# Two heavy pairs at the start of block A, and light pairs of block B in transfers of 1 MB

**Profiler page.** The page is one execution under the profiler, slowest core; times in us unless marked ns, Lnnn a source line. Parts: engine busy times, 40 slices in busy tenths (PEclk is TensorE's granted clock), DMA queues, the critical chain, the costliest instruction groups (busy, mean ns, idle before and its releaser), DMA issues.

```text
span 852.2 us, 10265 instructions; the slowest of 8 cores (846.7 to 852.2 us)
## 1 busy us (share of the span) xinstructions
PE 801.6 (94%) x3952; PEld 473.1 (56%) x3952; DVE 355.8 (42%) x611; ACT 329.2 (39%) x532; POOL 105.6 (12%) x92
## 2 busy tenths in 40 slices
PE   3879999999999999999999999999999999999954
PEld 1546665555444555557666666676654545655411
DVE  2329343433634335474869755454221121111322
ACT  3326355423454432456677653444321021111211
POOL 0215334100000000000223526000000000000011
PEclk9998999999999999999999999999999999999998
DMA  8998999999999999989999999996999999999995
GB/s 259 328 322 281 321 339 315 335 324 326 328 329 326 331 326 331 331 274 342 316 335 325 328 318 273 311 307 248 313 343 330 346 339 336 340 327 341 337 343 184
DMA packets 63793, 270.70 MB, mean 318 GB/s; under 512 B 7104, under 2 KB 7680, under 8 KB 53248
## 3 DMA queue, kind: packets, MB, share of 16 engines
q1 hardware_dynamic: 62448, 267.79, 95.8%
q10 hardware_dynamic: 1296, 2.25, 1.0%
HBM read 268.96 MB, written 1.05 MB: 317 GB/s over the span
## 4 chain that ended last, share of the span: by engine, by line
PE 81%; DMA 11%; DVE 3%; ACT 2%; SPq 1%; issue 1%; DVEq 0%; ACTq 0%
PE light L659 23%; PE heavy L678 12%; PE heavy L679 11%; PE heavy L680 11%; PE heavy L659 6%; DMA raw_l<-w_out 5%; DMA raw_h<-w_in 4%; PE side L786 3%; PE side L754 3%; PE light L634 3%; PE side L709 3%; DMA raw_l<-w_in 2%; PE side L659 1%; PE side L774 1%; PE side L744 1%; DVE w_lo L1123 1%
## 5 line engine op out<-in xcount | busy, mean ns | idle before, releaser
L659 PE MATMUL light<-raw_l,xa 128*64 128x512 f32 x544 | 125.7, 604 | 14.7 <-DMA raw_l<-w_in 14.7
L678 PE MATMUL heavy<-x_hl,w_hi 128*128 128x512 f32 x256 | 103.8, 405 | 10.7 <-DVE w_lo L1123 10.7
L679 PE MATMUL heavy<-x_hl,w_hi 128*128 128x512 f32 x256 | 101.5, 397 | 0.0
L680 PE MATMUL heavy<-x_hl,w_lo 128*128 128x512 f32 x256 | 101.2, 395 | 0.0
L1123 DVE TENSOR_TENSOR w_lo<-raw_h,w_hi 128x1024 fp32r<-128x1024 f32 x64 | 83.3, 1302 | 35.2 <-ACT w_hi L866 33.7
L659 PEld LDWEIGHTS light<-raw_l,xa 128*64 128x64 f32 x544 | 37.1, 138 | 89.4 <-issue 72.0
L866 ACT CAST w_hi<-raw_h 128x1024 fp32r<-128x1024 f32 x64 | 66.8, 1043 | 51.2 <-DMA raw_h<-w_in 51.2
L678 PE MATMUL heavy<-x_short,w_hi 128*128 128x320 f32 x256 | 83.4, 326 | 0.7 <-DVE w_lo L1123 0.7
L680 PE MATMUL heavy<-x_short,w_lo 128*128 128x320 f32 x256 | 79.1, 309 | 0.0
L679 PE MATMUL heavy<-x_short,w_hi 128*128 128x320 f32 x256 | 79.0, 309 | 0.0
L678 PEld LDWEIGHTS heavy<-x_hl,w_hi 128*128 128x128 f32 x256 | 49.0, 191 | 35.6 <-DVE w_lo L1123 19.9
(11 more groups left out here) (273 smaller groups left out, 1120.5 us busy)
## 6 DMA issues: line engine op xcount, KB each, us to landing
raw_l<-w_in SPq DMA_DIRECT2D x144, 512.0 KB, 12.9
raw_more<-w_in SPq DMA_DIRECT2D x80, 512.0 KB, 12.7
raw_h<-w_in SPq DMA_DIRECT2D x64, 512.0 KB, 12.0
raw_l<-w_out SPq DMA_DIRECT2D x20, 1024.0 KB, 14.1
raw_l<-w_out SPq DMA_DIRECT2D x32, 512.0 KB, 10.3
last_x<-w_out SPq DMA_DIRECT2D x12, 1024.0 KB, 13.4
last_a<-w_out SPq DMA_DIRECT2D x11, 1024.0 KB, 14.0
x_raw<-xT SPq DMA_DIRECT2D x16, 512.0 KB, 13.2
```

The source lines that it names most:

```text
L659: mm = pe.matmul(bank[kk * OWN:(kk + 1) * OWN, :], own, w[:, kk, :], start=start, stop=stop)
L678: pe.matmul(acc, wh, u_hi, start=start, stop=False)
L679: pe.matmul(acc, wh, u_lo, start=False, stop=False)
L680: mm = pe.matmul(acc, wl, u_hi, start=False, stop=stop)
```

**Old kernel.**

- time, median of 3 runs (lowest to highest): 851.66 us (848.32 to 867.8)
- the profiled execution's time, and its span on the slowest core: 854.02 us, 852.2 us
- spans of the 8 cores: 846.7 to 852.2 us
- TensorE matmul busy: 801.6 us, 94%
- VectorE, ScalarE, GpSimd busy: 42%, 39%, 12%
- transfers on the main queue: 267.79 MB, 95.8% of the span of 16 DMA engines
- read from HBM: 268.96 MB, 317 GB/s over the span
- transfers of light pairs of `w_in`: number, KB, median from issue to landing: 144 and 80, 512 KB, 12.9 and 12.7 us
- transfers of heavy pairs: 64, 512 KB, 12.0 us
- transfers of x: 16, 512 KB, 13.2 us

**Reference program.**

```python
def hybrid_layer(h, mem, pos, pre_g, w_in, ...):
    u = rmsnorm(h, pre_g)
    proj = u @ w_in                       # 4096 x 9216
    q_att, k_att, v_att, x_lru, q_mem, z_att, z_lru, z_mem = jnp.split(proj, idx, axis=-1)
    q_att, k_att = partial_rope(q_att, pos), partial_rope(k_att, pos)
    y_att = windowed_gqa_sink(q_att, k_att, v_att, sink)
    xc = centred_depthwise_conv(x_lru, conv_w, conv_b)
    y_lru = rglru_direction(xc, ..., reverse=False) + rglru_direction(xc, ..., reverse=True)
    y_mem = memory_cross_attention(q_mem, mem, mem_g, w_mem_kv)
    y = jnp.concatenate([rmsnorm(y_att, g_att) * jax.nn.silu(z_att),
                         rmsnorm(y_lru, g_lru) * jax.nn.silu(z_lru),
                         rmsnorm(y_mem, g_mem) * jax.nn.silu(z_mem)], axis=-1)
    return h + rmsnorm(y @ w_out, post_g)
```

**Modification.** Block A begins with two heavy units and then takes (4, 2), four times (6, 2) and twice (10, 2), in place of four (3, 1) and six (6, 2). The pair of x is loaded for whichever of its light and heavy units comes first, the fifth heavy pair is asked for earlier, and the 112 light units of block B share 56 transfers of 1 MB with 8 KB runs (a second copy of those columns of `w_in`, laid out in fours) in eight double slots laid over the same 16.

```diff
@@ -86,7 +86,7 @@
 N_PAR = sum(WIDTHS.values())
-GROUPS = ([(3, 1)] * 4 + [(6, 2)] * 6, [(14, 2)] * 8, [(6, 2)] * 8, [(6, 2)] * 8)
+GROUPS = ([(0, 2), (4, 2)] + [(6, 2)] * 4 + [(10, 2)] * 2, [(14, 2)] * 8, [(6, 2)] * 8, [(6, 2)] * 8)
@@ -134,6 +134,8 @@
 HR, LR, LR_MORE = 4, 8, 8
 QR, QR_MORE = LR // 2, 5
+PAIR_SLOTS = LR + LR_MORE
+LAST_SLOTS = PAIR_SLOTS + PAIR_SLOTS // 2
 QA = 2
 QA_PAIRS = -(-QA * 4 * BW // (2 * KEYS))
@@ -147,15 +149,21 @@
     if u == HEAVY_UNITS[0]:
         return -FIRST_AHEAD - 1
     if u in HEAVY_INDEX:
-        return max(HEAVY_UNITS[HEAVY_INDEX[u] - HR] + 2, u - LONG_AHEAD) if HEAVY_INDEX[u] > HR else u - FIRST_AHEAD
+        return max(HEAVY_UNITS[HEAVY_INDEX[u] - HR] + 2, u - LONG_AHEAD) if HEAVY_INDEX[u] >= HR else u - FIRST_AHEAD
     if u > HEAVY_UNITS[-1]:
         first = SHORT_AHEAD if u <= HEAVY_UNITS[-1] + 2 * QA else SHORT_AHEAD - 2
         return u - min(2 * (QR + QR_MORE), first + (u - HEAVY_UNITS[-1]) // 4)
     return u - (SHORT_AHEAD if u >= C_AT else min(LONG_AHEAD, FIRST_AHEAD + u // 8))
-LOAD_OF = {u: u if u < HEAVY_UNITS[-1] else UNIT_OF[ORDER[u][0:2] + (ORDER[u][2] // 2 * 2,)] for u in LIGHT_UNITS}
+def is_wide(u):
+    return B_AT <= u < C_AT or u > HEAVY_UNITS[-1]
+LOAD_OF = {u: UNIT_OF[ORDER[u][0:2] + (ORDER[u][2] // 2 * 2,)] if is_wide(u) else u for u in LIGHT_UNITS}
+WIDE_JOBS = sorted({ORDER[u][1] for u in LIGHT_UNITS if B_AT <= u < C_AT})
 LIGHT_LOADS = [u for u in LIGHT_UNITS if LOAD_OF[u] == u]
 LIGHT_LAST = {LOAD_OF[u]: u for u in LIGHT_UNITS}
 LOADS = sorted(HEAVY_UNITS + LIGHT_LOADS, key=load_turn)
@@ -170,7 +178,9 @@
 for _n, _u in enumerate(HEAVY_UNITS):
     SPLITS.setdefault(max(0, _u - split_ahead(_n)), []).append(_n)
 for _p in range(PAIRS):
-    KEEPS.setdefault(max(0, UNIT_OF["L", 0, _p] - KEEP_AHEAD), []).append(_p)
+    if UNIT_OF["L", 0, _p] < UNIT_OF["H", 0, _p]:
+        KEEPS.setdefault(max(0, UNIT_OF["L", 0, _p] - KEEP_AHEAD), []).append(_p)
+KEPT_EARLY = [_p for _ps in KEEPS.values() for _p in _ps]
 TOKENS_MET = max(UNIT_OF["H", H_V, QA_PAIRS - 1], UNIT_OF["L", J_OL - 1, PAIRS - 1])
@@ -178,19 +188,24 @@
 def ring_of_lights():
-    last = {s: -1 for s in range(LR + LR_MORE)}
-    wide = None
+    cells = [(s,) for s in range(PAIR_SLOTS)] + [(2 * q, 2 * q + 1) for q in range(PAIR_SLOTS // 2)]
+    cells += [(PAIR_SLOTS + q,) for q in range(QR_MORE)]
+    last = [-1] * PAIR_SLOTS + [TOKENS_MET] * QA + [heavy_end(H_V)] * (QR_MORE - QA)
     slots, before = {}, {}
     for u in LIGHT_LOADS:
-        if u < HEAVY_UNITS[-1]:
-            s = min(range(LR + LR_MORE if u < C_AT else LR), key=lambda i: (last[i], i))
+        if u < B_AT:
+            room = range(PAIR_SLOTS)
+        elif u < C_AT:
+            room = range(PAIR_SLOTS, PAIR_SLOTS + PAIR_SLOTS // 2)
+        elif u < HEAVY_UNITS[-1]:
+            room = range(LR)
         else:
-            if wide is None:
-                wide = [max(last[2 * q], last[2 * q + 1]) for q in range(QR)] + [TOKENS_MET] * QA + [heavy_end(H_V)] * (QR_MORE - QA)
-                last.update({LR + LR_MORE + q: w for q, w in enumerate(wide)})
-            s = min(range(LR + LR_MORE, LR + LR_MORE + QR + QR_MORE), key=lambda i: (last[i], i))
-        slots[u], before[u] = s, last[s]
-        last[s] = LIGHT_LAST[u]
+            room = list(range(PAIR_SLOTS, PAIR_SLOTS + QR)) + list(range(LAST_SLOTS, LAST_SLOTS + QR_MORE))
+        s = min(room, key=lambda i: (max(last[c] for c in cells[i]), i))
+        slots[u], before[u] = s, max(last[c] for c in cells[s])
+        for c in cells[s]:
+            last[c] = LIGHT_LAST[u]
     return slots, before
@@ -450,15 +465,17 @@
         def light_room(load):
             s = LIGHT_SLOT[load]
-            if s < LR + LR_MORE:
-                return raw_l[:, s, :, :] if s < LR else raw_more[:, s - LR, :, :]
-            q = s - LR - LR_MORE
-            return raw_l[:, 2 * q:2 * q + 2, :, :].rearrange("p a k c -> p (a k) c") if q < QR else raw_last[q - QR]
+            if s >= LAST_SLOTS:
+                return raw_last[s - LAST_SLOTS]
+            wide = s >= PAIR_SLOTS
+            first = 2 * (s - PAIR_SLOTS) if wide else s
+            ring, at = (raw_l, first) if first < LR else (raw_more, first - LR)
+            return ring[:, at:at + 2, :, :].rearrange("p a k c -> p (a k) c") if wide else ring[:, at, :, :]
         def raw_light(u):
             room = light_room(LOAD_OF[u])
-            return room if u < HEAVY_UNITS[-1] else room[:, 2 * (ORDER[u][2] % 2):2 * (ORDER[u][2] % 2) + 2, :]
+            return room[:, 2 * (ORDER[u][2] % 2):2 * (ORDER[u][2] % 2) + 2, :] if is_wide(u) else room
         def light_landing(load):
@@ -564,6 +581,8 @@
             def light_source(j, p):
+                if j in WIDE_JOBS:
+                    return w_wide[WIDE_JOBS.index(j), p // 2]
                 if j < J_OL:
                     return w_in[X_COL[j], p]
                 if is_mk(j):
@@ -580,8 +599,12 @@
                     sp.wait_ge(unit_done, LIGHT_BEFORE[u] + 1)
                 sp.dma_start(light_room(u), light_source(j, p)).then_inc(raw_l_in[LIGHT_SLOT[u]], 16)
-            tokens = [(-FIRST_AHEAD - 1 if p == 0 else UNIT_OF["L", 0, p] - X_AHEAD, p) for p in range(PAIRS)]
-            for i, u in enumerate(LOADS):
+            met = [min(UNIT_OF["L", 0, p], UNIT_OF["H", 0, p]) for p in range(PAIRS)]
+            tokens = [(-FIRST_AHEAD - 1 if p == 0 else max(met[p] - X_AHEAD, -FIRST_AHEAD + 1), p) for p in range(PAIRS)]
+            i = -1
+            for u in LOADS:
+                i += 2 if B_AT <= u < C_AT and u in LIGHT_LOADS else 1
                 while tokens and tokens[0][0] <= load_turn(u):
                     x_load(tokens.pop(0)[1])
                 if u in HEAVY_INDEX:
@@ -871,6 +894,7 @@
                 if n >= XR:
                     act.wait_ge(unit_done, halves_before(n))
                 if n < PAIRS:
+                    act.wait_ge(x_in[p % X_RAW], 16 * (p // X_RAW) + 16)
                     for kk in range(2):
                         ins = act.activation(hi[:, kk, :], x_raw[:, p % X_RAW, kk, :], ACT.Copy, scale=column("pre", 2 * p + kk))
                     ins.then_inc(x_hid, 1)
@@ -1079,6 +1103,8 @@
                     x_high(n)
                     split(n)
                     if n < PAIRS:
+                        if n not in KEPT_EARLY:
+                            x_keep(n)
                         x_square(n)
                 i = u
                 if i == DECAY_AT + 4:
@@ -1564,6 +1590,7 @@
     shared = {
         "memT": tiles_of(np.asarray(mem)[0], 4),
         "w_in": block_tiles(np.asarray(w_in)[0], 2),
+        "w_wide": np.ascontiguousarray(block_tiles(np.asarray(w_in)[0], 4)[[X_COL[j] for j in WIDE_JOBS]]),
         "w_mk": key_tiles(w_mem[:, :width]),
         "w_mv": block_tiles(w_mem[:, width:], 4),
         "w_out": block_tiles(np.asarray(w_out)[0], 4),
...
```

More of the change, by code:

```diff
@@ L256, with hymba @@
 FIN_AT = X_FREE + 6
-def hymba(nc, xT, memT, params, rope_kc, rope_ks, w_in, w_mk, w_mv, w_out, lru_w, band, ident_c, pairsum_c, x_own,
+def hymba(nc, xT, memT, params, rope_kc, rope_ks, w_in, w_wide, w_mk, w_mv, w_out, lru_w, band, ident_c, pairsum_c, x_own,
           post_c, out):
@@ L396, in hymba @@
         raw_h_in = [sem(f"raw_h_in{s}") for s in range(HR)]
-        raw_l_in = [sem(f"raw_l_in{s}") for s in range(LR + LR_MORE + QR + QR_MORE)]
+        raw_l_in = [sem(f"raw_l_in{s}") for s in range(LAST_SLOTS + QR_MORE)]
         hi_ready, lo_ready, unit_done = sem("hi_ready"), sem("lo_ready"), sem("unit_done")
@@ L1598 @@
     nc = bacc.Bacc("TRN2", target_bir_lowering=False, num_devices=1, dynamic_dma_scratch_size=1024)
-    names = ("xT", "memT", "params", "rope_kc", "rope_ks", "w_in", "w_mk", "w_mv", "w_out", "lru_w", "band", "ident",
+    names = ("xT", "memT", "params", "rope_kc", "rope_ks", "w_in", "w_wide", "w_mk", "w_mv", "w_out", "lru_w", "band", "ident",
              "pairsum", "x_own", "post")
```

**Predicted.** It took TensorE and the transfers both to be near their limits, with TensorE short of data in block A. The sum was 852 - 11 + 2 = 843 us, taken as 842, range 833 to 852 us.

**Effect.** Change in run time: -1.0%.

The changed kernel takes 841.75 us (median of 4 runs, 840.84 to 863.92) beside 851.12 us before: a ratio of 0.9898, 95% interval 0.9871 to 0.9924, so about 9 us or 1.0% faster. The profiled execution of before lies 3 us above its median, so the two spans, 852.2 and 839.0 us, differ by more (13.2 us) than the times do. In some runs the cores of one die show a lower clock and take about 25 us longer (one run of each kernel here, 867.8 and 863.92 us; without them the medians are 850.58 and 841.34 us), so the times and core spans of the experiments are of runs and cores without it, and some kernels have few such runs.

The account below looks back on a forecast made before the run.

Parts of the forecast that it names:

- Block A loses 3.6 and 5.8 us of waiting and some slow clock, and both waits vanish: Block A: 3.58 us before the second heavy pair, 5.8 us idle from 60 to 100 us; both nearly vanish.
- 11 us forecast: Block A: net gain of 11 us, from about 13 us of loss after its first matmul, less a later start.
- The first matmul comes 1 to 2 us later: Start of block A: needing both halves of x and w delays the first matmul 1 to 2 us, on a slow clock.
- Block B asks for 336 GB/s and lives on its lead: Block B: must be fed without its present lead; wide transfers at 334 GB/s, against 329, just keep TensorE nearly unbroken.
- A faster feed alone would be given back: From 550 to 600 us: transfers are only 87% busy, so a faster feed alone would be given back there.
- What TensorE gains in block A survives to the end: After block A: TensorE's gain survives because slots come free earlier and the transfer-bound ending starts earlier.
- 2 us lost to coarser slots and the entry to block C: Blocks B and C: 2 us taken back from the gain for coarser slots and the entry to block C.
- a shortage of data: Block A: TensorE loses time for want of data; 11 us of heavy work needing 2 MB goes ahead of the lights.

**Why the prediction was right.**

The main cause of the measured gain is that TensorE no longer waits in block A for a heavy pair whose transfer was issued too late. In the kernel before, the fifth heavy pair was the 34th transfer, behind the sixth and the seventh; TensorE stood for 6.45 us until it was there and then ran some 2.6 us longer on the slow clock. With nothing changed but the comparison that orders this transfer, the kernel took 844.3 us in place of 851.1, which is 6.8 of the 9 to 10 us gained; the mean span of the cores fell by 6.8 of 9.4 us. The rest, some 2 to 3 us, came with the other parts, and how it divides among them is not shown. The new order of block A, with two heavy pairs first, loses the smaller waits (1.8 to 3.6 us ahead of the second heavy pair), but has one for a pair of x in their place: behind the first matmul, up to 160 us, a core waits 9.9 to 12.6 us before, 2.2 to 5.4 us with the comparison alone and 2.6 to 4.0 us with the whole change. That the wide transfers are not the main cause is shown by the kernel with them alone, at 851.07 us; on top of the new order they may be worth some 2 us (mean core span 839.5 us without and 837.6 us with them).

Point by point:

- The time, 842 us forecast and 841.75 measured, and the range 833 to 852: held.
- Block A loses 3.6 and 5.8 us of waiting and some slow clock, and both waits vanish: held. The two waits and the slow matmuls behind them add up to 14.2 us before (3.58 + 6.45 idle, about 1.6 + 2.6 slow). The stretch from the first matmul to the same run of lights early in block B went from 152.5 to 141.7 us on the slowest cores, and from 152.2 to 141.9 us in the mean over eight. That run itself began 12.5 us earlier on the slowest cores and 11.2 us in the mean, beside 11 us forecast.
- The first matmul comes 1 to 2 us later, for it needs both halves of x and w: this step failed. It came at 11.50 us against 13.25, and over the eight cores at 10.1 to 12.3 us (mean 11.0) against 11.0 to 13.3 us (mean 12.0), so it came earlier if anything. The first unit now needs the first two transfers of the queue, where the first light unit needed the first and the fourth; that this is the reason is argued. In its place stood a cost that was not forecast: with ten lights ahead of two heavies, TensorE waited 2.96 us near the end of block A for a pair of x issued at 114.17 us, and ran 8 matmuls in 3.6 us behind it where others take 1.9.
- Block B asks for 336 GB/s and lives on its lead, so the wide transfers are needed to keep what block A gained: the rate was right, its weight was not. They gave 337 and 338 GB/s from 163 to 350 us in two profiles, and narrow ones with the same order 332; with these the kernel took 842.74, 842.83 and 847.39 us, and TensorE idled 1.9 us from 170 to 350 us against 0.8 to 1.7. So a shortfall of 1 to 2% cost TensorE at most about 1 us there, and no run shows that the wide transfers were needed.
- A faster feed alone would be given back: held, and sooner than forecast, from 350 to 400 us, where with the wide transfers alone the transfers were 91% busy, and 95% in the kernel before.
- What TensorE gains in block A survives to the end: held. From that run of lights in block B to the last matmuls of the projection it took 676.3 us before and 675.0 after, and 672 to 676 us on the slowest core of every kernel tried.
- 2 us lost to coarser slots and the entry to block C: not seen; that stretch did not grow.
- That the sum came out within 1 us is in part luck. The 1 to 2 us for the start and the 2 us for block B and C were taken off and did not come; the wait for x with its slow matmuls, 2.96 and about 1.7 us, was not in the sum and took their place.

The forecast gave the two waits to a shortage of data that heavy work in front would cure, and named the earlier turn of the fifth pair beside it. The order of issue was the larger part of it: with the same bytes, one transfer put 15 places ahead took the large wait away. The new order does the same without that comparison (841.75 us for the whole change with it put back), so either is enough for this wait.

The Trainium skill, "DMA: Bandwidth & Descriptors", section "Measured (HBM→SBUF, 128 partitions, SWDGE, issued from GpSimd)", advises to batch transfers to 1 MiB or more. The windows agree in direction, 338 against 328 to 332 GB/s in block B, but with these transfers alone the kernel was not faster: TensorE was busy for 70.00 of 70 us from 280 to 350 us with the slower feed as with the faster one.

**What to carry to other kernels.**

Where transfers are issued in one queue, write down its order beside the order of use: an item that stands behind items used later is worth a look before any rate is. Ahead of a long stretch in which the compute engine hardly stops, as block B was here, a wait taken away reached the end and a faster feed alone did not. When a change has several parts, run the smallest of them alone, since two parts may cure one fault.

**What the runs showed of the hardware.**

- A wait can cost TensorE more than its length. After 6.45 us of idle time, 13 matmuls of 128x512 came 0.43 us apart, the 1.2 GHz level, and then 0.23 us apart, at 2.4 GHz. For shorter waits the length alone does not tell what follows. In the kernel with only the fifth heavy pair asked for earlier, one core ran slowly at once after 2.04 us of idle time, a second after 2.92 us but not after 2.44 us, and a third went on at the full pace after 2.76 us. The Trainium skill, "TensorE: Matmul & The Clock Gate", section "Part 1: The HAM clock gate (the "warmup" mystery)", says that the slow clock of 1.2 GHz is the default and that activity releases it to 2.4 GHz; the two pitches agree.
- With all 8 cores reading, block B moved 337 to 338 GB/s a core with its light pairs in 1 MB transfers with runs of 8 KB. In 512 KB transfers with runs of 4 KB it moved 328 to 329 GB/s in the kernel before, and 332 GB/s with the new order of block A.
- The transfers of 1 MB took 19.2 to 19.7 us from issue to landing in the changed kernel and 12.3 to 13.4 us in the kernel with them alone, where TensorE came to block B 9 us later. This is mainly the order and not the size: transfers of 512 KB into the same slots took 12.7 us in the kernel before and 18.1 us with the new order. That slots come free later when TensorE is later, so that fewer transfers stand in the queue at a time, is argued and was not tried.
